# A hybrid attention layer on eight cores: copying the unnormalised attention accumulators from PSUM to SBUF before their denominators are inverted

## The chip, the cores and the metric

The kernel runs on all 8 cores of one Trainium2 chip, one batch element of 2048 tokens per core; the cores share nothing but the weights they read. The metric is the device time of the slowest core in microseconds (us): 1142.93 us, the median of two runs (1142.75 and 1143.11). About 2 per cent, 22.9 us here, is what a measurement of this kernel can tell from no change.

## What is computed

One decoder layer on x (2048 tokens by 1024 channels, kept transposed in SBUF). What matters for the change is its attention part, of two kinds of heads side by side:

```python
# 8 "FoX" heads: causal softmax attention, logits + cumulative log forget gate
s = einsum('bqhd,bkhd->bhqk', q, k) * scale + c[q] - c[k]      # causal mask
o = einsum('bhqk,bkhd->bqhd', softmax(s), v)
# 8 "SWA" heads: window of 128 keys, 2 shared K/V heads, relative bias, a sink per head
e = exp(s - m);  denom = sum(e) + exp(sink - m);  o = (e / denom) @ v
mix = concat(fox, swa) @ w_out                                  # then h += rmsnorm(mix)
# afterwards a feed-forward block (relu squared, 4096 wide) and a gated embedding block
```

## The kernel before

**Accumulators.** Neither kind of head normalises its probabilities. The value matrix carries a block of 64 columns of ones beside its 64 value columns, so that one matmul gives 64 rows of unnormalised output and 64 rows that each hold the denominator. The even heads go to PSUM bank 4 (ACCA: rows 0 to 63 output, rows 64 to 127 denominator), the odd heads to bank 5 (ACCB: the other way round). These two banks serve the whole attention part; there is no second pair.

**One group.** For a group of query columns the code does, in this order: the scores (matmuls into the two-bank tiles psa and psb, banks 0/1 and 2/3), their exponential (ScalarE, from a two-bank tile to one of two bf16 tiles PT0 and PT1), the value matmuls "PV" from PT into ACCA and ACCB; then the denominators out of ACCA and ACCB into a bf16 tile (DEN, which is RE or RO in turn), one matmul with a swap matrix that brings each denominator to the rows of its output, ln and exp(-x) of that on ScalarE (tile RC, which is DT or BCS), and two VectorE multiplies of the accumulators by RC into the SBUF tile OT (a part of ZO, bf16). In SWA (lines 662 to 719) a group is two blocks of 128 queries for four heads: 16 groups, 8 for each K/V head g; its denominators take four VectorE additions of the sink (64x256 each). In FoX (lines 775 to 829) a group is 512 queries (tg) for two heads: 4 groups for each of 4 head pairs p, with 4, 8, 12 and 16 key blocks j; its denominators take two copies, each on ScalarE or VectorE.

**The score banks.** A counter `sp_i` hands out the tiles psa and psb in turn, to every score pair and also to the swap matmul (lines 667, 705, 786 and 820). The swap product lies in the tile's first bank, and the next score tile of that turn writes there:

```python
swb = 2 * (sp_i[0] % 2)
sp_i[0] += 1
mm(PS[swb][:, :], SWAP[:, :], DEN[di][:, :], True, True, ...)
act(RC[di][:, :], PS[swb][:, :], AF.Ln, [("ps", swb)], [("rc", di)])
```

So in the group that follows, the first score pair has the other tile, and the second one (n0+1 in SWA, j=1 in FoX) finds its first bank free only when ln has read the swap product.

**What sets the order.** Every operation is recorded with the tiles it reads and writes. `add` (line 80) turns each read of a PSUM bank into a write, so that all users of one bank follow each other in the order of the code. `schedule` (line 125) is a list scheduler with fixed costs that writes out an order for each engine, and the chip executes each engine's list in that order with semaphore waits. An `anyop` (line 427) may land on ScalarE or VectorE. Where PE would wait, the scheduler fills in later work: in SWA g=0 the projections of g=1, in SWA g=1 those of FoX pair 0, in pair p those of pair p+1 (matmuls ps<-X,WS of 512 columns, and for V ps<-WS,X of 64 or 128 columns, into banks 6 and 7), which VectorE or ScalarE copies out. Pair 3 has nothing of this kind but a few output-projection matmuls.

## Time and profile before

| what | value |
|---|---|
| median of two runs | 1142.93 us (1142.75 to 1143.11) |
| profiled execution, device time | 1143.55 us |
| its span on the core shown (core 2, the slowest) | 1141.5 us |
| spans of the 8 cores | 1135.9 to 1141.5 us |
| mean granted TensorE clock of the 8 cores | 0.958 to 0.965 |
| busy: PE, VectorE (DVE), ScalarE (ACT) | 993.4, 603.7, 404.9 us |
| SWA groups (first to last denominator) | 105 to 210 us |
| FoX groups | 210 to 449 us |
| output projection, feed-forward, gate | 449 to 1141 us |

One execution was recorded by the hardware profiler. The span runs from its first to its last instruction; 2.05 us of the device time lie outside it. In the rows, L398 is any matmul, L407 any ScalarE and L416 any VectorE operation (each has one helper), so groups are told apart by their tiles, with buffer numbers left out: ps is any of banks 4 to 7. A matmul of 512 columns is shown as 0.38 us though the next can start 0.216 us after it; a row with x4 covers four instructions in a row.

### The profile page before, as it was taken

The page shows a single profiled execution, that of the slowest core. Times are in us where ns is not written, and L with a number is a line of the kernel's source. Part 1 is how long each engine was busy: PE and PEld are TensorE (multiplying, and loading weights), DVE is VectorE, ACT ScalarE, POOL GpSimd, SP SyncE. Part 2 cuts the span into 40 slices and gives each one's busy share as a digit, 9 for nine tenths or more (in the row PEclk, how much of TensorE's full clock was granted, in tenths as well). Part 3 has the DMA queues.
Part 4 walks back from the last instruction along what each step waited for, and adds up shares of the span by engine and source line. Part 5 has one row for each costly group of instructions (what it writes and reads, how often), then busy time and mean ns, then how long its engine had stood idle before and what let it go on. Part 6 is the DMA issues. An engine that isn't in the chain of part 4 may idle for free.

```text
span 1141.5 us, 20873 instructions; the slowest of 8 cores (1135.9 to 1141.5 us)
## 1 busy us (share of the span) xinstructions
PE 993.4 (87%) x5142; PEld 446.1 (39%) x5142; DVE 603.7 (53%) x933; ACT 404.9 (35%) x579; POOL 74.1 (6%) x79
## 2 busy tenths in 40 slices
PE   2379888899999889987999999987999999978882
PEld 0025454545454533432444444432444444433331
DVE  5488787743334221678666303147666204057776
ACT  3144656676767675564000001032000101034431
POOL 1020010000000000000000111100000111100000
PEclk9999999999999998996999999987999999999886
DMA  9745050202020420031556899990666999950223
GB/s 232 183 41 52 1 53 8 39 2 40 1 40 1 158 29 1 1 49 26 75 75 75 90 147 147 143 139 9 79 78 79 111 146 146 144 83 1 77 90 128
DMA packets 119350, 86.19 MB, mean 76 GB/s; under 512 B 21384, under 2 KB 109704, under 8 KB 118456
## 3 DMA queue, kind: packets, MB, share of 16 engines
q0 software_dynamic: 109232, 61.35, 45.4%
q1 hardware_dynamic: 10000, 23.52, 6.3%
q8 instruction: 43, 0.70, 0.3%
q14 instruction: 75, 0.61, 0.2%
HBM read 137.72 MB, written 8.49 MB: 128 GB/s over the span
## 4 chain that ended last, share of the span: by engine, by line
PE 72%; DVE 12%; issue 6%; ACT 6%; SPq 2%; DMA 2%; DVEq 0%; ACTq 0%
PE ps L398 39%; PE psa L398 17%; PE psb L398 15%; DVE X L416 4%; DVE hT L416 3%; SPq L465 2%; DVE ZO L416 2%; ACT PT L407 2%; DMA X<-maskS 2%; ACT RS L407 1%; DVE RE L416 1%; DVE RO L416 1%; ACT SQ L407 1%; DVE RS L416 1%; ACT L407 1%
## 5 line engine op out<-in xcount | busy, mean ns | idle before, releaser
L398 PE MATMUL ps<-X,WS 128*128 128x512 bf16 x968 | 244.5, 384 | 18.3 <-DVE X L416 11.0
L398 PEld LDWEIGHTS ps<-X,WS 128*128 128x128 bf16 x968 | 94.3, 98 | 129.3 <-issue 35.2
L398 PE MATMUL ps<-ZO,WS 128*128 128x512 bf16 x600 | 139.6, 382 | 0.0
L398 PE MATMUL ps<-SQ,ONESB 128*128 128x512 bf16 x144 | 65.0, 464 | 44.6 <-ACT SQ L407 26.4
L407 ACT ACTIVATE PT<-psa 128x1024 bf16<-128x1024 f32 (+2 forms) x96 | 87.0, 906 | 43.4 <-PE psa L398 35.4
L398 PE MATMUL psa<-ZO,WS 128*128 128x512 bf16 x440 | 101.3, 379 | 0.0
L407 ACT ACTIVATE PT<-psb 128x1024 bf16<-128x1024 f32 (+1 forms) x96 | 87.8, 915 | 29.0 <-PE psb L398 16.0
L450 POOL DMA_DIRECT2D WS<-w_ff x48 | 50.5, 1052 | 654.9 <-PE ps L398 350.7
L398 PE MATMUL psa<-X,WS 128*128 128x512 bf16 x336 | 84.4, 388 | 2.3 <-ACT BCS L407 1.5
L398 PEld LDWEIGHTS ps<-ZO,WS 128*128 128x128 bf16 x600 | 59.0, 98 | 69.9 <-issue 2.7
L398 PE MATMUL psb<-ZO,WS 128*128 128x512 bf16 x368 | 86.1, 383 | 0.0
L398 PE MATMUL psb<-X,WS 128*128 128x512 bf16 x328 | 79.8, 384 | 0.0
L407 ACT ACTIVATE SQ<-psa 128x512 bf16<-128x512 f32 x20 | 11.8, 597 | 155.5 <-DVE X L416 114.3
L416 DVE SCALAR_TENSOR_TENSOR X<-X,G,RS 128x512 f32<-128x512 f32 x80 | 57.9, 747 | 15.0 <-ACT RS L407 15.0
L398 PEld LDWEIGHTS psa<-ZO,WS 128*128 128x128 bf16 x440 | 42.9, 98 | 50.3
L398 PE MATMUL ps<-PT,ZO 128*128 128x512 bf16 (+3 forms) x222 | 54.1, 338 | 9.2 <-ACT PT L407 4.6
L398 PE MATMUL ps<-PT,hT 128*128 128x512 bf16 (+3 forms) x222 | 51.7, 325 | 6.1 <-DVE ZO L416 2.3
L416 DVE TENSOR_TENSOR hT<-hT,X 128x512 f32<-128x512 f32 x80 | 53.2, 689 | 3.7
L416 DVE COPY X<-ps 128x512 f32<-128x512 f32 x17 | 11.8, 692 | 78.6 <-PE ps L398 78.6
L398 PEld LDWEIGHTS psb<-ZO,WS 128*128 128x128 bf16 x368 | 36.3, 99 | 43.4 <-issue 1.9
L416 DVE TENSOR_SCALAR ZO<-ps 64x512 bf16<-64x512 f32 (+2 forms) x58 | 36.0, 620 | 31.6 <-PE ps L398 28.7
L398 PEld LDWEIGHTS ps<-SQ,ONESB 128*128 128x128 bf16 x144 | 14.6, 102 | 95.4 <-issue 91.1
(122 smaller groups left out, 1172.2 us busy)
## 6 DMA issues: line engine op xcount, KB each, us to landing
WS<-w_ff POOLq DMA_DIRECT2D x48, 1024.0 KB, 11.7
hT<-xT SPq DMA_DIRECT2D x4, 2048.0 KB, 24.5
yT<-hT SPq DMA_DIRECT2D x3, 2048.0 KB, 7.8
hT<-xT SPq DMA_DIRECT2D x4, 1024.0 KB, 9.0
WS<-w_in POOLq DMA_DIRECT2D x13, 256.0 KB, 6.3
WS<-w_out POOLq DMA_DIRECT2D x2, 1024.0 KB, 8.3
WS<-w_gate POOLq DMA_DIRECT2D x2, 1024.0 KB, 10.9
yT<-hT SPq DMA_DIRECT2D x8, 256.0 KB, 2.5
```

The costliest lines, as they stand in the source:

```text
L398: return pr.add("pe", lambda e: e.matmul(out, lhsT, rhs, start=start, stop=stop, skip_group_check=True), reads, writes, cost=c)
L407: return lambda e: e.activation(out, in_, func, **kw)
L416: return lambda e: getattr(e, fnname)(*args, **kw)
L450: r.append(e.dma_start(out=dst, in_=src))
L465: i = pr.add("sp", lambda e: e.dma_start(out=out, in_=in_), reads, writes, dma=group, cost=150.0, lat=2200.0 + nfree(out) * 128 * 4 / 200.0)
```

## The change

Right after the last PV matmul of a group, two new `anyop` copies take the unnormalised output rows of ACCA and ACCB to OT (64 rows by 512 columns each, rounded to bf16). The denominators, the swap matmul, ln and exp follow as before. The two final multiplies read OT and RC and write OT in place; they no longer read PSUM. All 32 groups are changed, so there are 64 more instructions. The last reader of banks 4 and 5 in a group is now the denominators' addition or copy, which stands behind the new copy of the same bank.

```diff
--- before.py
+++ after.py
@@ -693,6 +693,15 @@
                            [("pt", pti), ("VS", kb // 8, 1), ("VS", "ones")], [("ps", ACCB)])
                 phase(3.3)
                 di = (n0 // 2) % 2
+                tgk = n0 // 4
+                oA = OT[0:64, ch:ch + 2, n0 * 128:(n0 + 2) * 128].rearrange("p c (j t) -> p j c t", j=2)
+                oB = OT[64:128, ch:ch + 2, n0 * 128:(n0 + 2) * 128].rearrange("p c (j t) -> p j c t", j=2)
+                pA = PS[ACCA][0:64, :].rearrange("p (j c t) -> p j c t", j=2, c=2)
+                pB = PS[ACCB][64:128, :].rearrange("p (j c t) -> p j c t", j=2, c=2)
+                anyop([("ps", ACCA)], [("OT", ch, tgk, 0), ("OT", ch + 1, tgk, 0)], oA, (oA, pA, AF.Copy),
+                      "tensor_copy", (oA, pA))
+                anyop([("ps", ACCB)], [("OT", ch, tgk, 1), ("OT", ch + 1, tgk, 1)], oB, (oB, pB, AF.Copy),
+                      "tensor_copy", (oB, pB))
                 for c in range(2):
                     dve("tensor_scalar", [("ps", ACCA), ("c", "ske")], [("den", di, 1, c)],
                         DEN[di][64:128, :].rearrange("p (j c t) -> p j c t", j=2, c=2)[:, :, c, :],
@@ -708,14 +717,11 @@
                    [("den", di, a, c) for a in range(2) for c in range(2)] + [("c", "swap")], [("ps", swb)])
                 act(RC[di][:, :], PS[swb][:, :], AF.Ln, [("ps", swb)], [("rc", di)])
                 act(RC[di][:, :], RC[di][:, :], AF.Exp, [("rc", di)], [("rc", di)], scale=-1.0)
-                tgk = n0 // 4
-                dve("tensor_tensor", [("ps", ACCA), ("rc", di)], [("OT", ch, tgk, 0), ("OT", ch + 1, tgk, 0)],
-                    OT[0:64, ch:ch + 2, n0 * 128:(n0 + 2) * 128].rearrange("p c (j t) -> p j c t", j=2),
-                    PS[ACCA][0:64, :].rearrange("p (j c t) -> p j c t", j=2, c=2),
+                dve("tensor_tensor", [("OT", ch, tgk, 0), ("OT", ch + 1, tgk, 0), ("rc", di)],
+                    [("OT", ch, tgk, 0), ("OT", ch + 1, tgk, 0)], oA, oA,
                     RC[di][0:64, :].rearrange("p (j c t) -> p j c t", j=2, c=2), ALU.mult)
-                dve("tensor_tensor", [("ps", ACCB), ("rc", di)], [("OT", ch, tgk, 1), ("OT", ch + 1, tgk, 1)],
-                    OT[64:128, ch:ch + 2, n0 * 128:(n0 + 2) * 128].rearrange("p c (j t) -> p j c t", j=2),
-                    PS[ACCB][64:128, :].rearrange("p (j c t) -> p j c t", j=2, c=2),
+                dve("tensor_tensor", [("OT", ch, tgk, 1), ("OT", ch + 1, tgk, 1), ("rc", di)],
+                    [("OT", ch, tgk, 1), ("OT", ch + 1, tgk, 1)], oB, oB,
                     RC[di][64:128, :].rearrange("p (j c t) -> p j c t", j=2, c=2), ALU.mult)
 
         phase(4)
@@ -811,6 +817,12 @@
                 while pend:
                     emit_PV(pend.pop(0))
                 di = (p * 4 + tg) % 2
+                anyop([("ps", ACCA)], [("OT", p, tg, 0)], OT[0:64, p, tg * 512:(tg + 1) * 512],
+                      (OT[0:64, p, tg * 512:(tg + 1) * 512], PS[ACCA][0:64, :], AF.Copy), "tensor_copy",
+                      (OT[0:64, p, tg * 512:(tg + 1) * 512], PS[ACCA][0:64, :]))
+                anyop([("ps", ACCB)], [("OT", p, tg, 1)], OT[64:128, p, tg * 512:(tg + 1) * 512],
+                      (OT[64:128, p, tg * 512:(tg + 1) * 512], PS[ACCB][64:128, :], AF.Copy), "tensor_copy",
+                      (OT[64:128, p, tg * 512:(tg + 1) * 512], PS[ACCB][64:128, :]))
                 anyop([("ps", ACCA)], [("den", di, 1, 0), ("den", di, 1, 1)], DEN[di][64:128, :],
                       (DEN[di][64:128, :], PS[ACCA][64:128, :], AF.Copy), "tensor_copy",
                       (DEN[di][64:128, :], PS[ACCA][64:128, :]))
@@ -823,10 +835,11 @@
                    [("den", di, a, c) for a in range(2) for c in range(2)] + [("c", "swap")], [("ps", swb)])
                 act(RC[di][:, :], PS[swb][:, :], AF.Ln, [("ps", swb)], [("rc", di)])
                 act(RC[di][:, :], RC[di][:, :], AF.Exp, [("rc", di)], [("rc", di)], scale=-1.0)
-                dve("tensor_tensor", [("ps", ACCA), ("rc", di)], [("OT", p, tg, 0)],
-                    OT[0:64, p, tg * 512:(tg + 1) * 512], PS[ACCA][0:64, :], RC[di][0:64, :], ALU.mult)
-                dve("tensor_tensor", [("ps", ACCB), ("rc", di)], [("OT", p, tg, 1)],
-                    OT[64:128, p, tg * 512:(tg + 1) * 512], PS[ACCB][64:128, :], RC[di][64:128, :], ALU.mult)
+                oA = OT[0:64, p, tg * 512:(tg + 1) * 512]
+                oB = OT[64:128, p, tg * 512:(tg + 1) * 512]
+                dve("tensor_tensor", [("OT", p, tg, 0), ("rc", di)], [("OT", p, tg, 0)], oA, oA, RC[di][0:64, :], ALU.mult)
+                dve("tensor_tensor", [("OT", p, tg, 1), ("rc", di)], [("OT", p, tg, 1)], oB, oB, RC[di][64:128, :],
+                    ALU.mult)
         pr.retire("X2")
 
         phase(5)
```

The scheduler writes every list anew. VectorE in two SWA groups of g=0, in the kernel before (RE and RO rows are the denominators, ZO<-ps,DT and ZO<-ps,BCS the multiplies, other ZO<-ps rows copies of projections):

```order
L416 TENSOR_SCALAR RE<-ps,SKE 64x2x128 x4
L416 TENSOR_SCALAR ZO<-ps 64x512 x2
L416 TENSOR_TENSOR ZO<-ps,DT 64x2x2x128 x2
L416 TENSOR_SCALAR RO<-ps,SKE 64x2x128 x4
L416 TENSOR_SCALAR ZO<-ps 64x512 x2
L416 TENSOR_TENSOR ZO<-ps,BCS 64x2x2x128 x2
L416 TENSOR_SCALAR ZO<-ps 64x512
```

And two groups in the changed kernel (CAST ZO<-ps is the new copy of one bank; the other bank's copy is on ScalarE):

```order
L416 CAST ZO<-ps 64x2x2x128
L416 TENSOR_SCALAR RE<-ps,SKE 64x2x128 x4
L416 TENSOR_SCALAR ZO<-ps 64x512 x2
L416 TENSOR_TENSOR ZO<-ZO,DT 64x2x2x128 x2
L416 CAST ZO<-ps 64x2x2x128
L416 TENSOR_SCALAR RO<-ps,SKE 64x2x128 x4
L416 TENSOR_SCALAR ZO<-ps 64x512 x2
L416 TENSOR_TENSOR ZO<-ZO,BCS 64x2x2x128 x2
```

The copy stands between the multiplies of one group and the denominators of the next. PE between two swap matmuls of the same stretch, in the kernel before (ps4 and ps5 are ACCA and ACCB; psa<-ZO,IDB and psa<-hT are scores; WS rows are projections):

```order
L398 MATMUL psa<-RE,SWAP 128x512
L398 MATMUL ps6<-X1,WS2 128x512
L398 MATMUL ps6<-X2,WS2 128x512 x3
L398 MATMUL psa<-ZO,IDB 128x512
L398 MATMUL psa<-hT 128x256 x2
L398 MATMUL ps6<-X2,WS2 128x512
L398 MATMUL ps7<-X1,WS2 128x512 x4
L398 MATMUL ps4<-PT0,hT 128x256 x2
L398 MATMUL ps4<-PT1,hT 128x256 x2
L398 MATMUL ps5<-PT0,hT 128x256 x2
L398 MATMUL ps5<-PT1,hT 128x256 x2
```

And from a swap matmul on in the changed kernel:

```order
L398 MATMUL psb<-RO,SWAP 128x512
L398 MATMUL ps4<-PT0,hT 128x256
L398 MATMUL ps5<-PT0,hT 128x256
L398 MATMUL ps4<-PT0,hT 128x256
L398 MATMUL ps5<-PT0,hT 128x256
L398 MATMUL psa<-ZO,IDB 128x512
L398 MATMUL psa<-hT 128x256
L398 MATMUL psb<-ZO,IDB 128x512
L398 MATMUL psb<-hT 128x256 x2
L398 MATMUL psa<-hT 128x256
L398 MATMUL ps6<-X1,WS2 128x512
L398 MATMUL ps6<-X2,WS2 128x512 x4
```

The first half of the next group's PV matmuls (from PT0) moved up to the swap matmul; the second half (from PT1, the row after this piece) still stands behind the psb scores that need the swap product's bank. PE at a FoX group's end in pair 3, in the kernel before:

```order
L398 MATMUL psb<-RO,SWAP 128x512
L398 MATMUL ps6<-ZO,WS0 128x512 x4
L398 MATMUL psa<-ZO 128x512 x2
L398 MATMUL psb<-ZO 128x512
L398 MATMUL ps6<-ZO,WS0 128x512 x2
L398 MATMUL ps4<-PT0,ZO 128x512
L398 MATMUL ps4<-PT1,ZO 128x512
L398 MATMUL ps5<-PT0,ZO 128x512
L398 MATMUL ps5<-PT1,ZO 128x512
L398 MATMUL psb<-ZO 128x512 x2
```

And in the changed kernel:

```order
L398 MATMUL ps4<-PT0,ZO 128x512
L398 MATMUL psb<-RO,SWAP 128x512
L398 MATMUL ps5<-PT0,ZO 128x512
L398 MATMUL psa<-ZO 128x512 x2
L398 MATMUL psb<-ZO 128x512
L398 MATMUL ps4<-PT1,ZO 128x512
L398 MATMUL ps5<-PT1,ZO 128x512
L398 MATMUL psb<-ZO 128x512 x2
L398 MATMUL ps4<-PT0,ZO 128x512
L398 MATMUL ps5<-PT0,ZO 128x512
```

Here j=0's PV matmuls now stand around the swap matmul, and those of j=1 behind the psb score that needs its bank.

## Rows read from the trace of the kernel before

**Rows 1.** Windows: busy us (x instructions) of each engine; then granted clock, DMA share, GB/s.

```profile
105.00:153.00 48.00, 42.28 (x236) 20.91 (x234) 35.82 (x61) 27.59 (x36) 5.27 (x6) 1.00 0.24 22
163.00:210.00 47.00, 39.97 (x295) 23.10 (x293) 35.04 (x59) 29.29 (x41) 2.63 (x3) 1.00 0.19 19
...
269.20:328.00 58.80, 56.88 (x388) 28.80 (x385) 22.27 (x35) 41.97 (x53) 0.87 (x1) 1.00 0.12 20
...
387.60:449.00 61.40, 52.49 (x304) 23.66 (x302) 12.97 (x22) 41.63 (x54) 0.87 (x1) 0.92 0.30 78
```

**Rows 2.** Timeline, one SWA group: start, duration, engine, instruction, [idle before <-releaser].

```profile
142.29 2.03 DVE L416 TENSOR_SCALAR RE<-ps,SKE 64x256 bf16<-64x256 f32 x4
...
144.47 0.38 PE L398 MATMUL psa<-RE,SWAP 128*128 128x512 bf16 x1 [0.53 <-DVE RE L416]
...
144.94 0.60 ACT L407 ACTIVATE DT<-psa 128x512 f32<-128x512 f32 x1 [0.53 <-PE psa L398]
145.63 0.63 ACT L407 ACTIVATE DT<-DT 128x512 f32<-128x512 f32 x1
...
145.68 0.38 PE L398 MATMUL psa<-ZO,IDB 128*128 128x512 bf16 x1
...
146.36 1.41 DVE L416 TENSOR_TENSOR ZO<-ps,DT 64x512 bf16<-64x512 f32 x2 [2.04 <-ACT DT L407]
146.37 1.02 ACT L407 ACTIVATE PT<-psa 128x1024 bf16<-128x1024 f32 x1
...
147.19 1.32 PE L398 MATMUL ps<-PT,hT 128*128 128x256 bf16 x8
```

**Rows 3.** Timeline of VectorE alone: denominators and what stands between them.

```profile
105.12 2.03 DVE L416 TENSOR_SCALAR RE<-ps,SKE 64x256 bf16<-64x256 f32 x4 [0.82 <-PE ps L398]
...
148.52 2.03 DVE L416 TENSOR_SCALAR RO<-ps,SKE 64x256 bf16<-64x256 f32 x4
...
163.07 2.03 DVE L416 TENSOR_SCALAR RE<-ps,SKE 64x256 bf16<-64x256 f32 x4
165.47 1.76 DVE L416 MEMSET hT<- 32x2048 bf16 x1 [0.37 <-DVE RE L416]
...
170.84 2.18 DVE L416 TENSOR_SCALAR RO<-ps,SKE 64x256 bf16<-64x256 f32 x4 [0.19 <-PE ps L398]
...
207.63 0.49 DVE L416 TENSOR_SCALAR RO<-ps,SKE 64x256 bf16<-64x256 f32 x1
```

**Rows 4.** Timeline, the end of a FoX group in pair 3 (tg=2 to tg=3).

```profile
423.73 0.27 PE L398 MATMUL ps<-PT,ZO 128*128 128x128 bf16 x2
...
424.05 0.69 DVE L416 CAST RE<-ps 64x512 bf16<-64x512 f32 x1 [10.57 <-PE ps L398]
424.10 0.59 ACT L407 ACTIVATE RE<-ps 64x512 bf16<-64x512 f32 x1 [0.61 <-PE ps L398]
...
424.59 1.01 ACT L407 ACTIVATE PT<-psb 128x1024 bf16<-128x1024 f32 x1
...
425.00 0.38 PE L398 MATMUL psa<-RE,SWAP 128*128 128x512 bf16 x1 [0.56 <-DVE RE L416]
425.49 0.58 ACT L407 ACTIVATE DT<-psa 128x512 f32<-128x512 f32 x1
...
426.71 1.01 ACT L407 ACTIVATE PT<-psa 128x1024 bf16<-128x1024 f32 x1
426.90 1.41 DVE L416 TENSOR_TENSOR ZO<-ps,DT 64x512 bf16<-64x512 f32 x2 [2.16 <-ACT DT L407]
...
427.73 1.86 PE L398 MATMUL ps<-PT,ZO 128*128 128x512 bf16 x4 [1.13 <-DVE ZO L416]
```

**Rows 5.** Timeline of PE: the V projection that stands at the start of pair 2.

```profile
326.24 3.96 PE L398 MATMUL ps<-WS,X 128*128 128x128 bf16 x68
```

**Rows 6.** Windows behind the group's end of rows 4; columns as in rows 1.

```profile
428.00:432.00 4.00, 4.00 (x10) 1.11 (x9) 0.31 (x1) 2.05 (x2) 0.00 (x0) 0.50 0.00 0
...
436.00:440.00 4.00, 3.32 (x15) 1.09 (x14) 0.00 (x0) 3.31 (x5) 0.00 (x0) 1.00 0.00 0
```

## The prediction

> **What bounds the kernel now.** I read the stages first, then one group of each kind in order of time, then VectorE alone. In the windows [rows 1] the attention is where PE waits: 42.28 us busy of 48 and 39.97 of 47 in SWA, 56.88 of 58.80 in FoX pair 1, 52.49 of 61.40 in pair 3. Everything behind 449 us keeps its instructions, so I give it no change.
>
> In a SWA group [rows 2] one chain goes round. The four denominators start at 142.29 and take 2.03 us; the swap matmul starts at 144.47, ln at 144.94, exp(-x) at 145.63, the multiplies at 146.36 (1.41 us, after VectorE waited 2.04 us for ScalarE). Their PV matmuls wait for the multiplies, which are the last readers of the two banks, and start at 147.19; then denominators again. VectorE alone [rows 3] shows the beat: from 105.12 to 148.52 seven groups, 6.20 us each; from 170.84 to 207.63 six, 6.13 us each. A second chain runs inside the same beat: the psa scores wait until ln has read the swap product from their bank (ln ends at 145.54, scores at 145.68), their exponential starts at 146.37 and ends at 147.39, and the second half of the PV matmuls needs it. The change cuts the first chain. It lengthens the second.
>
> A FoX group's end [rows 4] is alike: last PV done at 424.00, denominators copied on two engines at once, swap 425.00, ln 425.49, multiplies 426.90, and the next group's PV for j=0 and j=1 at 427.73, 3.73 us after. But j=1's exponential, which also waited for ln, starts only at 426.71 and ends at 427.72: both chains end together.
>
> **The change in SWA.** Removed from the path: the multiplies, 1.41 us. Added: one copy per bank, 64 rows by 512 columns, one on VectorE and one beside it on ScalarE (by the nearest rows 0.69 and 0.59 us [rows 4]). The group's beat, counted from the start of the denominators by the offsets of [rows 2]: denominators end at 2.03, swap at 2.18, ln 2.65 to 3.25, scores in the freed bank at 3.39, their exponential 4.08 to 5.10. PE then needs about 0.13 us to start (the swap started 0.15 us behind the denominators), four matmuls of 256 columns take 0.43 us and their result about 0.16 us more: 5.82. The copy follows, 0.05 + 0.69 us, and the next denominators start at 6.57. The multiplies run from 4.07 to 5.48 and are hidden under this; so is the earlier first half of the PV matmuls. So 6.57 where 6.20 and 6.13 stood: the bank is free sooner, but what fills it is not. On VectorE the copy, the denominators, the 2.04 us wait and the multiplies add up to 6.2 us, which is the lower end if the second chain hides more than I think; 7.0 is the upper end, if both copies come one after the other.
>
> Seven beats of g=0 cost 7 x 0.37 = 2.6 us. In g=1 there are seven more. The first, from 163.07 to 170.84, is set by two memsets on VectorE [rows 3]; in the new order it holds denominators 2.03, two memsets of 1.76 with 0.37 before each, multiplies 1.41 and both copies 1.4: 9.1 for 7.8, +1.3. Another takes over a long and a short memset, estimated at 7.4, +1.2. Five cost 0.44 each, 2.2. Sum 7.3.
>
> Given back: between g=0 and g=1 (148.52 to 163.07, 14.55 us) 15 projection matmuls fewer stand on PE, which would be 3.2 us, but then the chain from scores to denominators binds there, and I take -0.9. At the entry to FoX the V matmuls are further on, -1.1. SWA in all: +5.3, from -3 (beats of 6.2 and the whole 3.2 us) to +12 (beats of 7.0).
>
> **The change in FoX.** In 9 of 16 groups the scheduler now puts both denominator copies on VectorE behind the new copy. After the last PV: copy to 0.74, denominators to 1.46 and 2.18, swap at 2.30 where it was at 1.00. So j=0's PV comes early, at about 1.8 for 3.73, but ln, the freed bank and j=1's exponential move out by 1.3: exponential at 4.1 to 5.1, j=1's PV at 5.25 where it was at 3.73. j=2's exponential, which had to wait until j=0's PV freed PT0, now follows at once, its PV at 6.15; before, by the same steps, 5.75 at full clock. I count +0.2 for each of 15 group ends, +3.0, with ends of -0.4 (the early j=0 shows) and +0.6 (j=1's delay shows).
>
> The second effect is filler. At the starts of pairs 2 and 3 the PE list holds 55 V matmuls where 106 stood, at 3.96/68 = 0.058 us [rows 5] 3.0 us less each; pair 1 gets five matmuls of 512 columns more, +1.1. So 4.9 us leave places where attention stands still. They went into the groups tg=1 and tg=2, where PE has little room: 1.9 us idle in a whole pair [rows 1]. Two pairs hold 3.5 us of the 4.9; net -3.5. FoX in all: -0.5, from -10 (all filler gains, group ends at -0.4) to +9 (no filler gain).
>
> **Sum.** 5.3 - 0.5 = +4.8 on the profiled execution's 1143.55 us. That lies 0.6 us above the median, so I forecast 1148 us. With 64 more instructions nothing else is added: the copies on ScalarE stand where it waited, and OT is not needed before the output projection.
>
> **Rivals.**
>
> A: the early release pays in full. Then a SWA beat falls to what PE itself issues: some 11 fillers of 512 columns and 6656 columns of attention, at 0.216 us per 512 columns 5.2 us, so 14 beats x 1.0 = 14 us; the three inner group ends of pair 3, where there is no filler, gain 1.7 each, 5 us. Time 1124. For it: PV is shown waiting for the multiplies [rows 4]. Against it: j=1's exponential ends in the same 0.01 us, and its bank is not freed sooner. The Trainium skill (Perfetto Trace Analysis, Optimizing Tensor Performance, Matmuls) speaks for this rival: matmul groups should rotate through different PSUM banks so that the evacuation of one overlaps the next. Here the trace shows that a group waits for two banks, one of the accumulators and one of the scores, and the change frees one. Chance 0.10.
>
> B: the clock falls in SWA. PE's idle share in a beat would grow from about 16 to 21 per cent. Behind the group's end of rows 4 the granted clock is 0.50 for some 6 us, the lower of its two levels [rows 6], after PE had waited in pieces for 3.7 us. At that level a beat's 5.2 us of matmuls take 10.4, 3.8 more than the beat has. Six of 14 beats would make 23 us, the point from which it decides, all of them 53; I put it at 1172. Against it: in 436 to 440, where PE waits for ScalarE in every pair of key blocks, the clock is 1.00 [rows 6], and in SWA it is 1.00 [rows 1]. The Trainium skill (TensorE: Matmul & The Clock Gate, A second HAM failure mode) speaks for this one: short PE idles between matmul groups that cycle through PSUM banks made the clock swing. The trace agrees at the group's end and not in SWA. Chance 0.06.
>
> C: the packing wins. SWA costs only the memset beats (+2.5, beats of 6.2 elsewhere) and gives back 2; the filler gain of 4.9 is whole and group ends gain 0.2 each: -7.5, time 1136. For it: pair 3 has 8.9 us of PE idle [rows 1]. Against it: in pairs 1 and 2 PE is full. Chance 0.20.
>
> **How the numbers follow.** My forecast has 0.64. The range 1132 to 1160 takes in C and the unknown ends of the two sums, and leaves A and B out, 0.16 together. Two per cent, 22.9 us, is what a measurement here can tell from no change: faster than 1120 needs more than A gives, 0.03; slower than 1166 is B, 0.06; the rest, 0.91, lies within.
>
> **What would show it.** Right: VectorE's denominators in SWA 6.5 to 6.6 us apart with the copy before them; the second PV half waiting for the exponential of the bank that ln freed; in FoX the swap 2.3 us after the last PV, and j=1's PV behind j=2's scores; SWA some 5 us longer, pairs 1 to 3 within 3 us. Wrong: denominators 6.2 us apart or less (A, C), a granted clock under 1.00 between 105 and 215 us (B), or a change behind the attention, which I excluded.

## The result and the profile after

The changed kernel takes 1151.18 us (median; 1150.10 to 1152.06), the kernel before 1142.85 us in the runs beside it. The ratio is 1.0072, with a 95% interval of 1.0061 to 1.0083: 8.2 us slower, within 2%. The profiled execution took 1151.42 us. The page of its profile begins so, for the slowest core:

```profile
span 1149.4 us, 20915 instructions; the slowest of 8 cores (1146.0 to 1149.4 us)
```

The windows of this core answer to [rows 1]. They lie on the marks of the work itself (from one group's denominators to another's, from one swap matmul to another) so that they hold the same groups: seven beats of g=0, six of g=1, FoX pair 1, FoX pair 3.

```profile
106.50:153.86 47.36, 40.72 (x227) 20.82 (x226) 38.18 (x65) 28.32 (x38) 2.63 (x3) 1.00 0.21 18
174.24:215.24 41.00, 35.09 (x292) 22.16 (x290) 32.41 (x56) 26.90 (x40) 0.27 (x1) 1.00 0.16 16
287.55:347.83 60.28, 57.56 (x388) 29.19 (x389) 26.78 (x43) 42.65 (x54) 0.87 (x1) 1.00 0.16 19
405.55:455.40 49.85, 39.94 (x186) 15.62 (x185) 10.80 (x16) 37.94 (x47) 0.00 (x0) 0.93 0.27 57
```

The seven beats of g=0 in the kernel before, by the same marks:

```profile
105.12:148.52 43.40, 38.36 (x218) 19.26 (x216) 31.95 (x55) 25.28 (x32) 2.63 (x3) 1.00 0.20 19
```

The reader is to see three things. The granted clock is 1.00 in SWA, so nothing was lost to the clock there. Seven beats of g=0 take 47.36 us (43.40 before) and TensorE has 40.72 us of work in them (38.36 before): more filler than before, but 6.64 us idle where 5.04 were. In pair 1 TensorE is nearly as full as it was, 57.56 of 60.28 us (56.88 of 58.80 in [rows 1]), and the pair is longer all the same.

VectorE alone, answering to [rows 3], gives the beat. The first row is the new copy that stands ahead of the first denominators. 106.50 to 153.86 is seven groups, 6.77 us each; the passage to g=1 is 11.45 us where it was 14.55; the first beat of g=1 is 8.93.

```profile
105.70 0.68 DVE L416 CAST ZO<-ps 64x512 bf16<-64x512 f32 x1 [0.82 <-PE ps L398]
106.50 2.03 DVE L416 TENSOR_SCALAR RE<-ps,SKE 64x256 bf16<-64x256 f32 x4
...
153.86 2.03 DVE L416 TENSOR_SCALAR RO<-ps,SKE 64x256 bf16<-64x256 f32 x4
...
165.31 2.03 DVE L416 TENSOR_SCALAR RE<-ps,SKE 64x256 bf16<-64x256 f32 x4
...
174.24 2.02 DVE L416 TENSOR_SCALAR RO<-ps,SKE 64x256 bf16<-64x256 f32 x4
```

For the experiments I need the program in stages. The times in the table are differences of such rows on the core named, which is the slowest of its run (of its die for den_first_fox); the last two columns give the median of the eight cores (for den_first_fox, of cores 4 to 7). "g=0" runs from the first denominators to those of the ninth group, so it holds the passage to g=1; "g=1" from there to the first swap matmul of FoX; "FoX" to its last swap matmul; "rest" to the end of the span. The first FoX swap is itself later where the copies stand ahead of it: fox_only has 1.3 us more in "g=1" with before's SWA.

| run (core) | first denominators at | g=0 | g=1 | FoX | rest | FoX, median | rest, median |
|---|---|---|---|---|---|---|---|
| before (2) | 105.12 | 57.95 | 55.36 | 228.40 | 694.67 | 227.18 | 692.45 |
| after (5) | 106.50 | 58.81 | 58.75 | 233.07 | 692.27 | 230.80 | 692.24 |
| swa_only (2) | 108.50 | 58.82 | 57.86 | 227.23 | 694.99 | 227.74 | 692.50 |
| fox_only (5) | 106.85 | 57.93 | 56.65 | 232.17 | 692.00 | 230.00 | 691.76 |
| swap_acc_line (5) | 107.74 | 60.51 | 55.06 | 221.20 | 693.89 | 222.31 | 691.38 |
| fox_line (0) | 105.90 | 57.95 | 56.66 | 219.11 | 694.48 | 219.11 | 692.66 |
| den_first (0) | 107.59 | 59.54 | 55.10 | 227.89 | 693.98 | 226.24 | 693.26 |
| den_first_fox (5) | 105.89 | 57.92 | 55.35 | 225.20 | 693.84 | 224.73 | 693.88 |
| den_first_split (3) | 106.70 | 55.53 | 55.04 | 225.52 | 694.61 | 224.40 | 693.21 |
| den_first_act (5) | 106.18 | 56.68 | 61.35 | 225.53 | 695.16 | 224.56 | 695.23 |
| swap_acc (6) | 105.38 | 57.71 | 54.48 | 225.22 | 693.91 | 223.48 | 692.06 |
| split_line (1) | 106.94 | 55.54 | 56.82 | 222.05 | 691.15 | 220.19 | 692.88 |
| acc_line (0) | 107.32 | 57.71 | 55.09 | 221.46 | 692.12 | 221.34 | 692.65 |

Of the 1.4 us by which the change starts later in the first column, 0.8 are its own: the copy starts at 105.70, as soon as the PV matmuls are done, and the denominators 0.80 us behind it. The other 0.6 lie within the spread: in one and the same run of the kernel before the first denominators start at 104.73 us on one core and at 106.90 on another.

FoX and "rest" differ between the cores of one run, too: before, FoX takes 225.65 to 228.40 us and the rest 691.56 to 694.67. g=0 and g=1 agree on all cores within 0.3 us, but for g=0 of den_first (57.78 to 60.55). So FoX and the rest are to be compared by their medians, and the ratios decide.

So the change cost 0.8 us ahead of the first denominators, 0.9 in g=0, 3.4 in g=1 and, by the medians, 3.6 in FoX. Behind the attention nothing is shown: 692.24 us for 692.45.

In some executions one die ran at a lower clock (one of the changed kernel's ten, 1278.82 us; two of split_line's four), and the ratios leave out those that were clearly longer, but that of den_first_fox still holds its profiled execution, 1155.75 us, whose trace is read on the other die.

### The profile page after: what moved, and what is told of

The parts are those of the page before. It is cut to its first block, busy times and chain, and to the rows that moved or that the text cites. A ratio compares the mean times of both kernels' runs of the same rounds, so it can differ in the third digit from the quotient of the medians.

```text
span 1149.4 us, 20915 instructions; the slowest of 8 cores (1146.0 to 1149.4 us)
## 1 busy us (share of the span) xinstructions
PE 991.2 (86%) x5142; PEld 446.3 (39%) x5142; DVE 630.2 (55%) x974; ACT 418.7 (36%) x602; POOL 74.1 (6%) x79
## 3 DMA queue, kind: packets, MB, share of 16 engines
q0 software_dynamic: 109232, 61.35, 42.9%
## 4 chain that ended last, share of the span: by engine, by line
PE 67%; DVE 13%; ACT 8%; issue 7%; SPq 3%; DMA 2%; DVEq 0%; ACTq 0%; POOLq 0%
PE ps L398 36%; PE psa L398 17%; PE psb L398 15%; DVE X L416 4%; ACT PT L407 3%; DVE hT L416 3%; SPq L465 3%; DVE ZO L416 2%; ACT RS L407 2%; DMA X<-maskS 2%; DVE RO L416 1%; DVE RE L416 1%; DMA WS<-w_in 1%; DVE RS L416 1%; ACT SQ L407 1%
## 5 line engine op out<-in xcount | busy, mean ns | idle before, releaser
L398 PE MATMUL ps<-X,WS 128*128 128x512 bf16 x968 | 241.2, 385 | 20.3 <-DVE X L416 12.9
L416 DVE CAST ZO<-ps 64x512 bf16<-64x512 f32 x31 | 21.2, 684 | 95.6 <-PE ps L398 87.5
```

The source lines that it names most:

```text
L398: return pr.add("pe", lambda e: e.matmul(out, lhsT, rhs, start=start, stop=stop, skip_group_check=True), reads, writes, cost=c)
L416: return lambda e: getattr(e, fnname)(*args, **kw)
```

## The experiments

Two theories stood against each other. The first is that of the prediction: a group also waits for the score bank in which the swap product lies until ln has read it, and the change delays that swap. The second is that the new copies cost as work, wherever they stand.

### Each half alone

*swa_only* takes the edit in SWA alone, *fox_only* that in FoX alone; the other half is the code of before.

> The copies stand in SWA alone; FoX is as it was. Theory (two chains): the SWA beats lose what they lost in the change, VectorE's denominators 6.7 to 6.8 us apart for 6.2, +4 in g=0 and +5 in g=1, and the two transitions give 5 back, so SWA +4 to +5 and nothing in FoX: 1147 (1145 to 1149). Rival (the packing): the loss of the changed kernel lies in the list's placing of filler over the whole attention, not in a part; then SWA alone costs less than 2, 1143 to 1145.

> The copies stand in FoX alone; SWA is as it was. Theory: +3 to +4, that is 1146 (1145 to 1148), half of it at the first group's end of pair 0, where the denominators and the swap stand behind the new copy, PE waits some 2 us and the granted clock falls to 0.50. My prediction's own figure was -0.5, 1142. Rival: FoX costs only because SWA hands it another filler; then FoX alone is 1142 to 1144 and the two halves together make up less than the whole +8.3.

Measured: swa_only 1149.70 us, ratio 1.0059 (1.0041 to 1.0076); fox_only 1147.54, ratio 1.0030 (1.0017 to 1.0042). Together 0.9% where the whole change cost 0.72 (0.61 to 0.83): the halves add up within their intervals, so each costs by itself. swa_only lies above my range: its SWA stages are 3.4 us longer in the trace, as in the change less 0.9 us, but its first group starts at 108.50, and its cores start late throughout (106.4 to 108.9). 0.8 us of that is the copy; the rest need not be the edit's: fox_only, with the SWA of before, starts at 106.85 to 108.07. In fox_only the seven beats of g=0 are before's to 0.01 us; the first swap of FoX comes 1.3 us later, and FoX is 2.8 us longer than before's by the medians (3.8 on the cores shown). The prediction had FoX at -0.5.

### The same copies, the swap product in another bank

This is the experiment that decides. The copies stay ahead of the denominators and the swap stays late. Only its product goes into accumulator bank ACCB, which the copy and the denominators have just emptied, instead of into a score bank. *swap_acc_line* does so in both halves, *fox_line* in FoX alone, with the SWA of before.

```
-                swb = 2 * (sp_i[0] % 2)
-                sp_i[0] += 1
+                swb = ACCB
```

> The change with one thing altered: the swap product goes into accumulator bank ACCB, which the copy and the denominators have just emptied, so no score bank holds it and the filler keeps both its banks. The copies still stand ahead of the denominators. Theory (the second chain through the score bank sets the 6.77 us beat): scores no longer wait for ln; ACCB comes free when ln ends, 0.8 + 2.18 + 1.07 = 4.0 us behind the PV result, so the beat falls to what VectorE or PE need, 5.3 to 6.0 us in SWA (0.8 to 1.4 us less in each of 14 beats, -11 to -20 against the change), of which the transitions take back half as filler returns there: 1138 (1130 to 1144). Rival (work added to VectorE and ScalarE costs, whatever the bank): beats stay at 6.6 or more, 1148 to 1153.

> SWA as before; in FoX the copies as in the change, but the swap product in ACCB. The swap itself still stands 2.3 us behind the last PV, as in fox_only. Theory (what costs in FoX is that j=1's scores wait for ln in the score bank, so that its exponential starts at about 4.1 instead of 1.6 us): the groups tg=0 to 1 of pairs 1 and 2 fall from 12.3 to 10.3 us, FoX from 232.2 to 221 to 226, time 1138 (1135 to 1142). Rival (the late swap itself, at which the in-order TensorE stands): 12 us and 1145 to 1149, as fox_only.

Measured: swap_acc_line 1141.85 us, ratio 1.0005 (0.9989 to 1.0020); fox_line 1136.92, ratio 0.9939 (0.9924 to 0.9954). One other bank took away all that the change cost, and in FoX alone it makes it a gain of 0.6%. The work is the same, the copies are there; the second theory falls. Most of it came back in FoX: 222.31 us for 230.80 by the medians.

ScalarE's rows in pair 1, from the end of tg=1 on, show how; VectorE's first copy stands ahead of them. First the kernel before: its last PV is done at 288.90, where VectorE's first copy of the denominators starts.

```profile
288.90 0.69 DVE L416 CAST RO<-ps 64x512 bf16<-64x512 f32 x1 [5.20 <-PE ps L398]
...
289.44 1.00 ACT L407 ACTIVATE PT<-psa 128x1024 bf16<-128x1024 f32 x1
290.34 0.58 ACT L407 ACTIVATE BCS<-psb 128x512 f32<-128x512 f32 x1
291.01 0.63 ACT L407 ACTIVATE BCS<-BCS 128x512 f32<-128x512 f32 x1
291.83 1.02 ACT L407 ACTIVATE PT<-psb 128x1024 bf16<-128x1024 f32 x1 [0.18 <-PE psb L398]
293.78 1.02 ACT L407 ACTIVATE PT<-psa 128x1024 bf16<-128x1024 f32 x1 [0.92 <-PE ps L398]
294.70 1.02 ACT L407 ACTIVATE PT<-psb 128x1024 bf16<-128x1024 f32 x1
```

Then the change, where VectorE's first copy starts at 297.51:

```profile
297.51 0.68 DVE L416 CAST ZO<-ps 64x512 bf16<-64x512 f32 x1 [2.56 <-PE ps L398]
...
298.17 1.02 ACT L407 ACTIVATE PT<-psa 128x1024 bf16<-128x1024 f32 x1
300.32 0.60 ACT L407 ACTIVATE BCS<-psb 128x512 f32<-128x512 f32 x1 [1.12 <-PE psb L398]
300.97 1.02 ACT L407 ACTIVATE PT<-psa 128x1024 bf16<-128x1024 f32 x1
301.89 0.62 ACT L407 ACTIVATE BCS<-BCS 128x512 f32<-128x512 f32 x1
302.41 1.02 ACT L407 ACTIVATE PT<-psb 128x1024 bf16<-128x1024 f32 x1
304.78 1.02 ACT L407 ACTIVATE PT<-psb 128x1024 bf16<-128x1024 f32 x1 [1.35 <-PE psb L398]
```

Then fox_line, where it starts at 288.31:

```profile
288.31 0.68 DVE L416 CAST ZO<-ps 64x512 bf16<-64x512 f32 x1 [3.15 <-PE ps L398]
...
288.97 1.02 ACT L407 ACTIVATE PT<-psa 128x1024 bf16<-128x1024 f32 x1
289.89 1.02 ACT L407 ACTIVATE PT<-psb 128x1024 bf16<-128x1024 f32 x1
291.12 0.60 ACT L407 ACTIVATE BCS<-ps 128x512 f32<-128x512 f32 x1 [0.21 <-PE ps L398]
291.81 0.63 ACT L407 ACTIVATE BCS<-BCS 128x512 f32<-128x512 f32 x1
292.43 1.02 ACT L407 ACTIVATE PT<-psa 128x1024 bf16<-128x1024 f32 x1
293.35 1.02 ACT L407 ACTIVATE PT<-psb 128x1024 bf16<-128x1024 f32 x1
```

PT rows are exponentials of scores, DT and BCS rows are ln and exp(-x). Count from the copy. Before, the second score exponential (j=1, bank psb, which ln had to leave first) starts 2.93 us behind it and the fourth 5.80. In the change ln starts at 2.81, j=2's exponential from the other score tile goes first at 3.46, then exp(-x), and j=1's at 4.90; the fourth starts at 7.27. In fox_line the second starts at 1.58, ahead of ln, because no score bank holds the swap product, and the fourth at 5.04. The swap itself is as late there as in the change, 2.34 us behind the copy, so it is not its lateness that costs. These offsets are the same within 0.02 us at the ends of tg=0, 1 and 2 of pairs 1 and 2, but for the fourth exponential and that of j=0. The groups tg=0 to 1 of pairs 1 and 2 follow: 11.28 and 11.29 us from swap to swap before, 12.30 and 12.30 in the change, 10.30 and 10.31 in fox_line.

In SWA the bank explains a part only. swap_acc_line's beats fall from 6.77 to 6.28 us (109.91 to 153.85 between the swaps of eight groups), not to the 5.3 to 6.0 that I had expected, and its passage to g=1 is 16.57 us. g=0 and g=1 together take 115.57 us, where the change has 117.56 and the kernel before 113.31. So for the other 2.3 us this run does not rule the second theory out; den_first below, with as many copies, is within 1.1 us of the kernel before there (114.37 for 113.28, medians of the cores). What bounds the 6.28 I have not settled. In its rows the first PV matmuls of a group wait for VectorE's denominators (0.92 us at 128.80, 0.82 at 134.53), so the order of VectorE's list is a candidate.

*swap_own* was to do the same with a bank of the filler: `swb = genbank()` in both halves.

> The change, with the swap product written to one of the two banks that the projections' filler uses, so that no score waits for ln. Theory: both chains are cut, the SWA beat falls to what PE issues, 5.2 to 5.9 us with the copy ahead of the denominators still in place: SWA -5 to -15 against before, FoX 0 to -5, time 1130 (1122 to 1140). Rival 1 (the bank of the swap is no bound): 1150 to 1153. Rival 2 (the filler now waits for its bank, as the swap product lies in it until ln is done): SWA beats stay at 6.2 or above, 1143 to 1155.

Measured: 1223.97 us, ratio 1.0706 (1.0688 to 1.0725). It is no test of the second chain, because the edit changed something else: the kernel keeps the users of a bank in the order of the code, so the projections of the next stage, which come later in the code, could not pass the swaps of this one. In g=0 the first matmul of a projection comes at 153.02 us, behind the seventh group's denominators, and the passage from g=0 to g=1 is 31.4 us. Two neighbouring beats show what follows:

```profile
129.75:135.71 5.96, 2.35 (x13) 1.32 (x14) 4.60 (x8) 3.05 (x4) 0.00 (x0) 0.78 0.00 0
135.71:143.22 7.51, 6.61 (x31) 3.41 (x29) 3.98 (x8) 3.54 (x5) 0.00 (x0) 0.72 0.00 0
```

And 2 us within the second of them:

```profile
137.50:139.50 2.00, 2.00 (x9) 1.15 (x8) 0.23 (x1) 0.64 (x2) 0.00 (x0) 0.50 0.00 0
```

TensorE works 2.35 of 5.96 us, then 6.61 of 7.51, and the granted clock (the first number behind POOL's busy time) is 0.78 and 0.72: after the idle stretch of the first beat a part of the second runs at 0.50, the lower of the two levels. This is the clock loss of rival B, which the change itself did not have in SWA. The Trainium skill (TensorE: Matmul & The Clock Gate, A second HAM failure mode) tells of such a swing where matmul groups cycle through PSUM banks with small idles between them. This run shows the swing, at 0.72 to 0.79 over a beat, though with longer idle stretches, of 1.8 to 1.9 us in the first beat shown. SWA in the changed kernel, idle for 6.64 of 47.36 us, does not show it, at 1.00.

### The denominators ahead of the copies

*den_first* keeps the copies but puts them behind the denominators, in both halves; *den_first_fox* does so in FoX alone, with the SWA of before. The edit of SWA (FoX alike):

```
-                anyop([("ps", ACCA)], [("OT", ch, tgk, 0), ("OT", ch + 1, tgk, 0)], oA, (oA, pA, AF.Copy),
-                      "tensor_copy", (oA, pA))
-                anyop([("ps", ACCB)], [("OT", ch, tgk, 1), ("OT", ch + 1, tgk, 1)], oB, (oB, pB, AF.Copy),
-                      "tensor_copy", (oB, pB))
                 for c in range(2):
                     dve("tensor_scalar", [("ps", ACCA), ("c", "ske")], [("den", di, 1, c)],
...
+                anyop([("ps", ACCA)], [("OT", ch, tgk, 0), ("OT", ch + 1, tgk, 0)], oA, (oA, pA, AF.Copy),
+                      "tensor_copy", (oA, pA))
+                anyop([("ps", ACCB)], [("OT", ch, tgk, 1), ("OT", ch + 1, tgk, 1)], oB, (oB, pB, AF.Copy),
+                      "tensor_copy", (oB, pB))
                 swb = 2 * (sp_i[0] % 2)
```

> The change, but with the denominators read before the copies, in SWA and in FoX; the accumulators are still free before the multiplies. Theory (it is the delay of the second chain by the copy that costs): the SWA beat is 5.8 us (2.18 to the swap, 2.65 to ln, 3.39 to the freed scores, 4.08 to 5.10 their exponential, 5.82 the PV result), 14 x -0.35 = -5 against before, FoX's swap back at 1.0 us behind the last PV, FoX 0 to -2: 1137 (1134 to 1142), under both kernels. Rival (the copies cost as work, 64 more instructions on VectorE and ScalarE): 1148 to 1152, as the change.

> SWA as before; in FoX the copies behind the denominators. Theory: the swap is back at 1.0 us behind the last PV, ln frees the bank 1.3 us earlier than in fox_only, groups tg=0 to 1 of pairs 1 and 2 10.3 us, FoX 228 and the time 1142 (1139 to 1144). Rival (the copies cost as work): 1145 to 1149, as fox_only.

Measured: den_first 1146.60 us, ratio 1.0019 (1.0008 to 1.0031); den_first_fox 1141.91, ratio 1.0001 (0.9973 to 1.0029). The order gives back most of the loss: the interval lies below that of the change. In FoX the swap is back (1.0 us behind the last PV), the groups tg=0 to 1 take 10.34 us and the stage, by the medians, 226.2 and 224.7, under before's 227.2. The interval of den_first_fox holds 1, so its 2.5 us of FoX are read from the traces alone. But den_first missed its 1137. Its beats are 6.20 us in g=0, no shorter than before's; I had said 5.8. Both copies stand on VectorE there, and I took VectorE for the bound:

```profile
107.59:151.01 43.42, 37.31 (x212) 19.22 (x213) 40.03 (x68) 25.78 (x33) 2.63 (x3) 1.00 0.21 19
```

It is busy 40.03 of 43.42 us. So I moved one copy of SWA to ScalarE (*den_first_split*, shown) or both (*den_first_act*: `act` for bank A too):

```
-                anyop([("ps", ACCA)], [("OT", ch, tgk, 0), ("OT", ch + 1, tgk, 0)], oA, (oA, pA, AF.Copy),
-                      "tensor_copy", (oA, pA))
-                anyop([("ps", ACCB)], [("OT", ch, tgk, 1), ("OT", ch + 1, tgk, 1)], oB, (oB, pB, AF.Copy),
-                      "tensor_copy", (oB, pB))
...
+                dve("tensor_copy", [("ps", ACCA)], [("OT", ch, tgk, 0), ("OT", ch + 1, tgk, 0)], oA, pA)
+                act(oB, pB, AF.Copy, [("ps", ACCB)], [("OT", ch, tgk, 1), ("OT", ch + 1, tgk, 1)])
```

> Denominators first, as in the run den_first, but in SWA the copy of bank A stands on VectorE and that of bank B on ScalarE; there the list had put both on VectorE, which was busy 74.2 of 80.9 us in the beats (2.03 denominators + 1.41 copies + 1.40 multiplies + 1.4 evacuations = 6.2). Theory (VectorE is the bound of den_first's 6.1 us beat): 0.7 less on VectorE, beat 5.6 to 5.9, SWA -3 to -6 against den_first, of which filler at the transitions takes back a part: 1142 (1138 to 1145). Rival (PE and the list bound it): beats 6.1 as there, 1145 to 1148.

> As the run den_first_split, with both SWA copies on ScalarE. Theory (VectorE is the bound of den_first's beat): VectorE has 1.4 less, but ScalarE now 0.6 + 0.6 us of copies in front of or behind ln and the exponentials (busy 50.3 of 80.9 us in den_first's beats, 63 then): beat 5.6 to 6.2, 1143 (1138 to 1148). Rival (ScalarE's ln and the next exponential wait behind the copies): beats 6.5, 1148 to 1153.

Measured: den_first_split 1139.80 us, ratio 0.9966 (0.9939 to 0.9993); den_first_act 1146.88, ratio 1.0045 (1.0029 to 1.0060). The first became faster, but not as the theory said: its beats got longer, 6.39 us.

```profile
106.70:151.44 44.74, 40.16 (x232) 21.46 (x231) 36.66 (x63) 30.03 (x40) 2.63 (x3) 1.00 0.21 19
```

```profile
106.18:155.72 49.54, 43.80 (x328) 24.98 (x327) 34.55 (x59) 32.94 (x46) 2.63 (x3) 1.00 0.20 17
```

VectorE is idle for 8.1 of 44.74 us now and the beat is no shorter, so VectorE was not its bound alone. What fell is the passage to g=1, 10.79 us where den_first has 16.12 (14.4 to 17.2 over its cores). The list had laid more projection matmuls into the beats (TensorE 40.16 us for 37.31; 37.3 to 37.9 over den_first's cores). Compare the table: g=0 takes 55.5 to 60.5 us in all runs but swap_own, with beats from 5.4 to 7.1 us. A beat that is shorter leaves filler for the passage, a longer one takes it along. den_first_act shows the limit: beats of 7.08 us hold 43.80 us of TensorE work, the passage is 7.14, g=0 is 56.7, but in g=1, where it has little filler left to take along, the long beats cost 6 us.

### Combinations

*swap_acc* shortens both chains in SWA and FoX: the denominators of bank B, its copy (in SWA on ScalarE), the denominators of bank A, the swap product into ACCB, the copy of A. *split_line* has the SWA of den_first_split and the FoX of fox_line, *acc_line* the SWA of swap_acc and the FoX of fox_line.

```
+                for c in range(2):
+                    dve("tensor_scalar", [("ps", ACCB), ("c", "ske")], [("den", di, 0, c)],
...
+                act(oB, pB, AF.Copy, [("ps", ACCB)], [("OT", ch, tgk, 1), ("OT", ch + 1, tgk, 1)])
+                for c in range(2):
+                    dve("tensor_scalar", [("ps", ACCA), ("c", "ske")], [("den", di, 1, c)],
...
+                dve("tensor_copy", [("ps", ACCA)], [("OT", ch, tgk, 0), ("OT", ch + 1, tgk, 0)], oA, pA)
+                swb = ACCB
```

> Copies, with the order changed: denominators of bank B, then its copy on ScalarE, denominators of bank A, the swap product into bank B, copy of A on VectorE. Theory: both chains are short (swap 2.2 us behind the PV result, both accumulators free 3.3 us behind it where 5.5 stood, scores never wait for ln): beat 5.2 to 5.9, FoX group ends at or under before's, 1132 (1125 to 1140), the fastest of the set. Rival (PE is full once filler is counted: a shorter beat only moves filler to the ends of the stages): beats under 6.0 but the time 1140 to 1146, as before.

> The SWA of den_first_split with the FoX of swap_acc_line. Theory: the two gains add as far as filler lets them, FoX 221 to 226: 1136 (1132 to 1140), the fastest so far. Rival (filler is worth the same everywhere): 1138 to 1142, no better than its parts.

> The SWA of swap_acc (beats of 5.6 us) with the FoX of swap_acc_line. Theory: 1136 (1132 to 1140). Rival (filler is worth the same everywhere): 1138 to 1142.

Measured: swap_acc 1138.87 us, ratio 0.9969 (0.9956 to 0.9982); split_line 1134.48 and 1135.79, ratio 0.9923 (0.9903 to 0.9943); acc_line 1138.10, ratio 0.9949 (0.9929 to 0.9969). All three beat both kernels. swap_acc has beats of 5.60 us in g=1 and 5.40 in g=0 (108.56 to 146.33 between the swaps of eight groups), as forecast, and the passage to g=1 grew to 19.3 us from swap to swap: there its rival was right, g=0 is only 0.24 us shorter than before's. The time lies in the theory's range, at its upper end, and the gain is mostly FoX's, 223.48 us for 227.18 by the medians. acc_line lies in both its ranges and settles nothing between them. split_line is the fastest, fox_line next; their intervals overlap, so which of the two is faster stays open; both are faster than before, by some 0.8 and 0.6%.

## Why the prediction was right, and which step failed

The forecast of 1148 us, with a range of 1132 to 1160, stands beside 1151.2; "within 2%" was right, and so was the mechanism: the change lengthens the chain through the score bank. The sum was not: SWA came out near its term, by luck in part, and FoX did not. FoX makes 4.1 us of difference to the sum, more than the whole miss of 3.2.

**The second chain in SWA: right.** One group of the changed kernel, answering to [rows 2]:

```profile
139.61 0.68 DVE L416 CAST ZO<-ps 64x512 bf16<-64x512 f32 x1 [0.37 <-PE ps L398]
...
140.40 2.03 DVE L416 TENSOR_SCALAR RO<-ps,SKE 64x256 bf16<-64x256 f32 x4
...
142.57 0.38 PE L398 MATMUL psb<-RO,SWAP 128*128 128x512 bf16 x1 [0.80 <-DVE RO L416]
...
143.05 0.60 ACT L407 ACTIVATE BCS<-psb 128x512 f32<-128x512 f32 x1 [1.44 <-PE psb L398]
...
143.79 0.38 PE L398 MATMUL psb<-ZO,IDB 128*128 128x512 bf16 x1
...
144.47 1.40 DVE L416 TENSOR_TENSOR ZO<-ZO,BCS 64x512 bf16<-64x512 bf16 x2 [0.64 <-ACT BCS L407]
144.48 1.02 ACT L407 ACTIVATE PT<-psb 128x1024 bf16<-128x1024 f32 x1
...
145.65 0.60 PE L398 MATMUL ps<-PT,hT 128*128 128x256 bf16 x4
145.90 0.69 DVE L416 TENSOR_SCALAR ZO<-ps 128x512 bf16<-128x512 f32 x1
...
146.63 0.69 DVE L416 CAST ZO<-ps 64x512 bf16<-64x512 f32 x1
```

Offsets from the denominators at 140.40: swap 2.17 (predicted 2.18), ln 2.65 (2.65), scores in the freed bank psb 3.39 (3.39), their exponential 4.08 (4.08), the second half of PV 5.25 (5.23). The multiplies at 144.47 release nothing that is waited for. That the score bank is the reason, and not the copies as work, was only argued in the prediction. fox_line shows it for FoX; for SWA swap_acc_line shows it for 2.0 of the 4.2 us between the first denominators and the first swap of FoX, and den_first, with the copies behind the denominators, has beats of 6.20 us again.

**The SWA beat: 6.57 forecast, 6.77 measured.** Three of the seven beats of g=0 are what I worked out: the one that ends at 140.40 began at 133.78, 6.62 us. Three others take 6.83 (the first 6.99), because of one row that I had left out: an evacuation of the projections (145.90, 0.69 us) stands ahead of the copy on VectorE, so the copy starts at 146.63, 0.98 us behind the PV matmuls, where at 139.61 it waited for TensorE alone. Seven beats cost +3.96 where I had 2.6. In g=1 the beats cost +5.37 (49.93 for 44.56) where I had 4.7; its first beat came out at 8.93 for 9.1, the other memset beat at 7.29 for 7.4.

**Given back between the stages: under-counted.** The passage to g=1 became 3.10 us shorter; I took 0.9 and kept 3.2 as the bound. The entry to FoX gave 1.98 (8.82 us for 10.80) where I took 1.1. So SWA is 3.96 + 5.37 - 3.10 - 1.98 = +4.25, and with the 0.8 us of the copy ahead of the first denominators, which I had not counted, about +5.0, beside +5.3. That it comes so near is luck: the beats cost 2.0 us more than I had, and the two passages gave back 3.1 more. The chain from scores to denominators that I thought would bind in the passage did not.

**FoX: the step that failed.** I summed it to -0.5; from its first swap to its last it came to +3.6 by the medians, on the cores shown to +4.7, and there to +3.9 from the first swap to the last group's first copy. The end of a group I had right where no filler stands. Pair 3, tg=2 to 3, answering to [rows 4]:

```profile
434.99 0.68 DVE L416 CAST ZO<-ps 64x512 bf16<-64x512 f32 x1 [10.48 <-PE ps L398]
...
436.82 0.38 PE L398 MATMUL ps<-PT,ZO 128*128 128x512 bf16 x1 [0.15 <-ACT PT L407]
...
437.33 0.38 PE L398 MATMUL psa<-RE,SWAP 128*128 128x512 bf16 x1
...
439.03 1.01 ACT L407 ACTIVATE PT<-psa 128x1024 bf16<-128x1024 f32 x1
...
440.19 0.59 PE L398 MATMUL ps<-PT,ZO 128*128 128x512 bf16 x2 [1.26 <-ACT PT L407]
...
441.11 0.59 PE L398 MATMUL ps<-PT,ZO 128*128 128x512 bf16 x2
```

From 434.99: j=0's PV at 1.83 (1.8 forecast), swap 2.34 (2.30), j=1's exponential 4.04 (4.1), its PV 5.20 (5.25), j=2's PV 6.12 (6.15). In pairs 1 and 2, though, j=1's exponential starts at 4.90 and its PV, at 303.66, 6.15 us behind the copy: ScalarE's list has j=2's exponential and exp(-x) ahead of it. I had taken the timetable of pair 3 for all pairs. The term "+0.2 for each of 15 group ends" is therefore too small (its own steps, 6.15 for 5.75, gave +0.4, and I halved that without a reason): from copy to copy the six groups tg=0 to 1, 1 to 2 and 2 to 3 of pairs 1 and 2 became 0.76 to 1.56 us longer, 6.2 us in all, filler moved into them included. How much of that is filler the traces do not part. In fox_line, with the same copies and the swap product in ACCB, the three groups of pair 1 take 44.67 us; the kernel before has 47.43, the change 50.76. The starts of pairs 2 and 3 did shrink, by 2.3 us each (11.84 to 9.52 and 11.81 to 9.52) where I had 3.0, and that of pair 1 grew by 0.8. My net of -3.5 for filler was thus never paid: pairs 1 and 2, 96 to 97% full before, became 1.0 and 0.6 us longer, each taken from the first copy behind its tg=0 to that of the next pair.

Pair 0 lost 2.0 us from its first swap to its last, which I had not seen at all. At the end of tg=1 (the expectation of fox_only calls it the first group's end) VectorE's copy to ZO starts at 234.04, both denominators are copied on ScalarE behind it, one after the other, and the swap starts at 236.17, 2.13 us behind the copy, with nothing else for TensorE to do. The granted clock then falls, answering to [rows 6]; the third window is in pair 3:

```profile
234.00:236.00 2.00, 0.89 (x5) 0.20 (x2) 1.60 (x3) 1.22 (x4) 0.00 (x0) 1.00 0.02 6
238.00:240.00 2.00, 2.00 (x6) 0.66 (x5) 1.94 (x3) 1.52 (x3) 0.00 (x0) 0.50 0.01 2
409.00:411.00 2.00, 1.16 (x4) 0.27 (x3) 1.37 (x2) 1.33 (x3) 0.00 (x0) 0.50 0.98 263
```

The dip in pair 0 is on all eight cores: the step from the swap of tg=1 to that of tg=2, 16.08 us at clock 1.00 before, takes 17.7 to 18.4 at 0.90 or 0.91 on seven of them, and on the eighth the step ahead of it falls, to 0.75. In pair 3 the dips depend on the core, before as well. Its step from tg=0 to tg=1 in one run of the kernel before, on core 1 and on core 2:

```profile
397.32:408.29 10.97, 9.06 (x50) 4.13 (x51) 2.76 (x4) 8.62 (x13) 0.00 (x0) 1.00 0.76 108
397.33:409.44 12.11, 10.33 (x50) 4.47 (x50) 2.76 (x4) 8.72 (x13) 0.00 (x0) 0.86 0.70 102
```

That step has a dip on five of the eight cores before and on two in the change (12.77 and 13.94 us for 11.31). The step to the last group's swap has one on six before (20.69 to 21.83 us for 20.15) and on none in the change (19.80). So the dips have in part moved from one group end to another. The profile of before shows a core with both dips of pair 3, that of the change a core with the one in its first step; these steps are where FoX differs between cores.

**Behind the attention: right.** I gave it nothing. On the cores shown it became 2.4 us shorter, but the rest takes 691.56 to 694.67 us on the eight cores before and 691.60 to 692.48 in the change, with medians of 692.45 and 692.24.

**The rivals.** A (early release pays in full) did not come, since PV was not what the group waited for alone. With the second wait cut too, fox_line gains 0.6%, not the 1.6% that I gave A; how much of it is the early release and how much the freed score bank, no run parts. The rule of the Trainium skill that spoke for A (Perfetto Trace Analysis, Optimizing Tensor Performance, Matmuls), rotating matmul groups through PSUM banks, did not pay in the change, at 1.0072, where only the accumulators' banks came free sooner. B did not come in the change (1.00 throughout SWA) and came in swap_own. C's gain from filler came at the passage to g=1 (-3.10 us) and at the starts of pairs 2 and 3 (-2.3 each), but the groups in between cost more than that.

## What to carry to other kernels

Before freeing a bank early, follow a group to every bank it waits for: here PV was shown waiting for the accumulators, and j=1's exponential, waiting for another bank, ended in the same 0.01 us. What is put ahead of the second chain lengthens it: the copies ahead of the denominators made the SWA beat 6.77 us for 6.20, behind them 6.20. A product that lies in the bank just emptied instead of in one that is wanted next turned a loss of 0.7% into none, and in FoX into a gain of 0.6%. And where a list fills idle time with later work, judge a whole stage: seven beats of 5.40 us (swap_acc) and of 7.08 (den_first_act) differ by 12 us, and their g=0 by 1.0. Before a stage is compared between two profiles, see how much it differs between the cores of one: 2.75 us here in FoX.

## What the runs showed of the hardware

A multiply that reads its first operand from SBUF in bf16 takes as long as one that reads PSUM in f32: two of them 1.40 us (144.47 above), 1.41 before [rows 2]. So copying first saved VectorE nothing. And idle time alone does not tell whether the clock falls. SWA kept 1.00 with 6.64 of 47.36 us idle in small pieces, and the group end in pair 0, with 1.11 of the 2 us from 234 to 236 idle, was followed by 0.50. At the same group end in swap_acc_line TensorE stands still for 2.06 us on each of the eight cores (on core 5, this row):

```profile
235.13 0.38 PE L398 MATMUL ps<-RO,SWAP 128*128 128x512 bf16 x1 [2.06 <-DVE RO L416]
```

On five of them the clock then falls to 0.50, and FoX takes 222.04 to 223.37 us; on the other three, core 5 among them, it stays at 1.00, and FoX takes 221.02 to 221.20.
